# A decoder block on eight cores: the memory's key and value products two row tiles later in TensorE's order

## The edit

The 16 memory products stand behind row tiles 2 to 16 (with product 15 directly behind product 14) instead of behind row tiles 0 to 15. ScalarE's copies of their results move by two tiles as well. Products, slabs and data are the same.

```diff
@@ def pe(e): for t in range(NT):
                     pe_rows(e, 0, t, NCH, A, W)
                     if t >= 2:
                         pe_turn(e, 0, t - 2)
-                    if t == 0:
+                    if t == 2:
                         e.wait_ge(*mem_in.past())
-                    if t < 16:
-                        pe_memory(e, t)
+                    if t >= 2:
+                        pe_memory(e, t - 2)
+                pe_memory(e, NT - 2)
                 for k, (dc, b) in enumerate(q_order):
                     pe_q(e, 0, dc, b)
@@ def act_norm(e, ln): for t in range(NT):
                         act_cast(e, ln, t - 1)
                     if t >= 2:
                         act_turned(e, ln, t - 2)
-                    if ln == 0 and 1 <= t < 17:
-                        act_memory(e, t - 1)
+                    if ln == 0 and t >= 3:
+                        act_memory(e, t - 3)
+                if ln == 0:
+                    act_memory(e, NT - 3)
+                    act_memory(e, NT - 2)
                 act_cast(e, ln, NT - 1)
                 act_turned(e, ln, NT - 2)
                 act_turned(e, ln, NT - 1)
```

## What the kernel has to compute

```python
mix = _hybrid_mixer(x, ...)                      # ends in einsum('bsc,cd->bsd', mixed, w_out)
x = _layer_norm(ALPHA * x + mix, ln1_g, ln1_b)
xa = _memory_cross_attention(x, mem, xa_wq, xa_wkv, xa_wo)
x = _layer_norm(ALPHA * x + xa, ln2_g, ln2_b)
ff = _conv_ffn(x, ...)
x = _layer_norm(ALPHA * x + ff, ln3_g, ln3_b)

def _memory_cross_attention(x, mem, wq, wkv, wo):
    q = _heads(jnp.einsum('bsd,dc->bsc', x, wq), 4, 256)
    kv = jnp.einsum('bmd,dc->bmc', mem, wkv)     # does not depend on x
    k, v = jnp.split(kv, 2, axis=-1)
    ...
    p = jax.nn.softmax(logits, axis=-1)
    o = jnp.einsum('bhqm,bhmd->bhqd', p.astype(v.dtype), v)
    return jnp.einsum('bsc,cd->bsd', _merge(o), wo)
```

## Baseline

| | |
|---|---|
| time, median of 3 | 1460.73 us (1458.98 to 1462.63) |
| the profiled execution's own time; span of its slowest core | 1460.42 us; 1458.9 us |
| spans of the 8 cores | 1440.7 to 1458.9 us |
| busy, share of the span | TensorE 93%, ScalarE 63%, VectorE 62%, GpSimd 22% |
| stretch of the row tiles on TensorE, core 0 | 700.8 to 795.2 us |
| idle before L1505 (memory keys), until a slab landed | 8.6 us |
| idle before L1548 (queries), until a slab landed | 13.5 us |
| idle before L1535 (turns), until a cast ended | 0.8 us |
| ScalarE's square of one tile (L1650); cast (L1662); copy into XT (L1669) | 1148; 1055; 1010 ns |
| VectorE's residual sum of half a tile (L1779); its steps L1795 and L1803 | 684; 1278 and 1283 ns |

### One profiled run, no edit

The page is one execution under the profiler, slowest core; times in us unless marked ns, Lnnn a source line. Parts: engine busy times, 40 slices in busy tenths (PEclk is TensorE's granted clock), DMA queues, the critical chain, the costliest instruction groups (busy, mean ns, idle before and its releaser), DMA issues.

```text
span 1458.9 us, 34290 instructions; the slowest of 8 cores (1440.7 to 1458.9 us)
## 1 busy us (share of the span) xinstructions
PE 1359.0 (93%) x10837; PEld 773.7 (53%) x10837; DVE 898.1 (62%) x1771; ACT 926.4 (63%) x1601; POOL 327.1 (22%) x365
## 2 busy tenths in 40 slices
PE   2899999999999999999599699999999999989997
PEld 1566656656665666655255354445555555544443
DVE  1665565566556746752477154997888888844444
ACT  0268876898879988999277135787666666631111
POOL 1202121234222421220111000004454444520000
PEclk8999999999999999997799899999999999999999
DMA  9263323622361533120664510233333333312332
GB/s 147 46 101 60 59 47 72 110 38 53 60 110 31 88 60 56 34 47 15 146 159 117 101 30 16 87 131 88 51 63 53 61 59 52 65 52 87 116 115 101
DMA packets 29819, 108.75 MB, mean 75 GB/s; under 512 B 3560, under 2 KB 3944, under 8 KB 24400
## 3 DMA queue, kind: packets, MB, share of 16 engines
q0 software_dynamic: 19696, 69.61, 28.7%
q1 hardware_dynamic: 9952, 36.95, 7.2%
HBM read 159.37 MB, written 16.78 MB: 121 GB/s over the span
## 4 chain that ended last, share of the span: by engine, by line
PE 43%; ACT 2%; DMA 2%; issue 2%; DVE 2%; ACTq 0%; POOLq 0%; POOL 0%; DVEq 0%
PE ps L1593 21%; PE ps L1525 15%; PE ps L1548 4%; DMA at_WU<-wslab 2%; PE ps L1577 1%; ACT at_junk L1650 1%; PE ps L1559 1%; DVE at_y L1779 1%; ACT at_xb L1662 1%; PE ps L1535 0%; PE ps L1570 0%; PE ps L1509 0%; PE ps L1505 0%; ACT at_XT L1669 0%; DVE at_st L1783 0%
## 5 line engine op out<-in xcount | busy, mean ns | idle before, releaser
L907 ACT ACTIVATE sb_PT<-ps,sb_Bk 128x512 bf16<-128x512 f32 (+3 forms) x640 | 374.3, 662 | 68.5 <-PE ps L624 58.0
L1593 PE MATMUL ps<-at_XT,at_WU 128*128 128x413 bf16 (+1 forms) x1760 | 309.1, 338 | 0.9 <-DVE at_TA L1847 0.9
L1593 PEld LDWEIGHTS ps<-at_XT,at_WU 128*128 128x128 bf16 x1760 | 171.5, 98 | 137.4 <-issue 1.3
L1494 POOL TENSOR_TENSOR at_H<-at_TG,at_TA 128x411 bf16<-128x411 f32 (+1 forms) x110 | 116.4, 1058 | 252.7 <-ACT at_TG L1739 252.6
L1847 DVE SCALAR_TENSOR_TENSOR at_TG<-ps,sb_pp,at_TG 128x411 f32<-128x411 f32 (+1 forms) x220 | 140.8, 640 | 51.4 <-ACT at_TG L1731 51.4
L1525 PE MATMUL ps<-at_WD,at_H 128*128 128x512 bf16 x704 | 155.1, 384 | 4.7 <-POOL at_H L1494 4.7
L710 PE MATMUL ps<-sb_WA,at_xb 128*128 128x256 bf16 x1024 | 124.6, 276 | 21.0 <-DMA sb_WA<-winA 18.5
L1847 DVE SCALAR_TENSOR_TENSOR at_TA<-ps,sb_pp,at_TA 128x411 f32<-128x411 f32 (+1 forms) x220 | 139.8, 635 | 5.3 <-ACT at_TA L1731 5.3
L651 PE MATMUL ps<-sb_V,sb_PT 128*128 128x65 bf16 x2368 | 136.1, 198 | 7.2 <-ACT sb_PT L907 4.2
L651 PEld LDWEIGHTS ps<-sb_V,sb_PT 128*128 128x128 bf16 x2368 | 107.5, 100 | 54.9 <-issue 30.8
L624 PE MATMUL ps<-sb_QT,sb_KT 64*128 64x512 bf16 (+3 forms) x640 | 126.1, 384 | 0.8
(11 more groups left out here) (225 smaller groups left out, 2035.2 us busy)
## 6 DMA issues: line engine op xcount, KB each, us to landing
at_xb<-xP POOLq DMA_DIRECT2D x32, 1024.0 KB, 10.5
at_WU<-wslab POOLq DMA_DIRECT2D x68, 256.0 KB, 4.3
at_xin<-xn SPq DMA_DIRECT2D x16, 512.0 KB, 3.7
x2s<-at_X SPq DMA_DIRECT2D x16, 512.0 KB, 2.6
at_xo_in<-x2s SPq DMA_DIRECT2D x16, 512.0 KB, 4.2
out<-at_xo SPq DMA_DIRECT2D x16, 512.0 KB, 3.5
at_WD<-w_down POOLq DMA_DIRECT2D x22, 256.0 KB, 4.1
sb_WB<-winB POOLq DMA_DIRECT2D x4, 1024.0 KB, 18.9
```

The costliest lines, as they stand in the source:

```text
L907: e.activation(out=PT[no % NPT][:, 0:512 - off], in_=ps[sring.of.get((t, x), 0)][:, 0:512 - off], func=AF.Exp, scale=0.125, bias=Bk[j][:, ...
L1494: e.tensor_tensor(out=H[:, i, 411 * j:411 * j + m], in0=TG[k][:, 0:m], in1=TA[k][:, 0:m], op=ALU.mult).then_inc(*gated(i, j))
L1593: mm = e.matmul(ps[k][:, 0:w], WU[n % 4][:, c, :], XT[:, c, 411 * j:411 * j + w], start=(c == 0), stop=(c == NCH - 1))
```

## A guess before measuring

It took TensorE, idle 8.62 us for the first memory slab, as the bound: row tile 3 10.0 us earlier, less about 1 us for other cores and late x tiles, giving 1451.5 us, range 1448.8 to 1455.5.

## On the chip

About level: a run takes 0.41% less time than it did.

| | before | after |
|---|---|---|
| median of the device times | 1460.84 us | 1454.88 us |
| ratio after/before, 95% interval | | 0.9959 (0.9949 to 0.997) |
| span of the slowest core, profiled execution | 1458.9 us | 1452.4 us (core 0) |
| profiled execution's own time | 1460.42 us | 1453.99 us |

The kernel is 6.0 us faster (medians), by its interval 4.4 to 7.5 us. One disturbed execution on each side is left out of the ratio.

The account below looks back on a forecast made before the run.

Parts of the forecast that it names:

- 10.0 less about 1 us: Row tile 3 starts 10.0 us earlier; about 1 us off for other cores and late tiles of x.
- Row tiles 1 and 2 take over the slab's wait: Head of the stage: both tiles run in TensorE's 8.62 us idle time, at 3.62 us each, ending about 713.4 us.
- A new wait of about 1.9 us ahead of turn 0: Head of the stage: TensorE waits about 1.9 us for ScalarE's cast of tile 0, estimated to end at 715.3 us.
- The forecast's chain to tile 0's cast: VectorE from 707.6, ScalarE from 709.3 us; squares 1.15 us each, small steps 0.6 each, cast 1.05, ending at 715.3 us.
- the strongest reason for a smaller gain: Residual tiles 1, 2 land some 3 us late, turns 0, 1 stall, 6 to 7 us lost: about 1457.5 us; within 0.3%: 0.07.
- Its likeliest case: Whole kernel: 1451.5 us, with about 1 us taken off for the other cores and late tiles of x.
- The earlier end of the row tiles reaches the end of the kernel: After row tile 16: next weights' load and second query slab start 10 us earlier, and everything behind shifts.
- The two products left over: After row tile 16: two memory products, about 0.9 us each, fall into TensorE's idle time before the second query slab.

Follow-up runs that it names:

- the far end alone moved: Kernel before the change, with only memory products 14 and 15 moved behind row tile 16: 1459.28 us, ratio 0.999 (0.9981 to 0.9999).

## Looking back

### Why the prediction was right on the direction and high on the size

The forecast was 1451.5 us, 9.3 us faster (its terms, 10.0 less about 1 us, give 9.0), range 1448.8 to 1455.5 us, with 0.92 on faster by over 0.3%. Measured: 1454.88 us, 6.0 us faster (ratio 0.9959), near the upper end of the range.

**Main cause of the gain.** TensorE stood idle at the head of the stage until the first memory slab (the weights of the first memory product) had landed, 8.62 us on the slowest core and 4.73 to 8.61 us on the others, while row tiles 1 and 2 were ready. The change puts their 7.08 us of work there, and row tile 3 starts 19.14 instead of 25.61 us after the first row tile. With products one row tile later, and not two, the kernel took 1456.55 us, 4.4 of the 6 us; with products 14 and 15 alone moved behind the last row tile it took 1459.28 us, 1.7 us faster (interval 0.1 to 2.8 us). By subtraction about 4.3 us of the gain are the head's; the head was not changed alone.

**Row tiles 1 and 2 take over the slab's wait: right.** They ran at the high clock at 3.54 us each (forecast 3.62), and no wait for a slab is left at the head on any core.

**A new wait of about 1.9 us ahead of turn 0, TensorE's transposition of tile 0: the step that was mis-sized.** It measured 4.60 us on core 0 (1.56 to 4.98 us over the cores). The forecast's chain to tile 0's cast had no wait for x tile 1, the input rows that VectorE adds to tile 1; VectorE was free for it at 709.66 us, and it landed at 712.6 us. VectorE ends tile 0 only behind tile 1's residual sum, and ScalarE casts tile 0 only behind tile 1's square, so that lateness of 2.97 us reached TensorE in full. With the residual of tiles 1 to 3 taken from data already there, the wait was 1.37 us (1.6 us as the mean of the cores, against 3.6) and the kernel took 1452.17 us: about the forecast's size. So most of the wait was the x tile's; 1.37 us of it stay with the engines' order. It is this order, too, that makes tile 0 wait for tile 1's x tile; an order in which both engines end tile 0 first was not tried. The forecast did name late x tiles as the strongest reason for a smaller gain, and put their full price at 6 to 7 us, for about 3 us at each of turns 0 and 1; turn 0 did come 3 us late, turn 1 waited only 0.45 us on core 0 (up to 1.68 us elsewhere). Its likeliest case took off about 1 us, for this and the other cores together.

**Why the x tile was late.** It was in flight together with the memory and the four slabs. With those issued only once x tile 1 had landed, it landed 6.85 us after the first row tile's start on core 0 and not 12.81 us. In the kernel before, the same lateness was there and cost nothing: x tile 1 took 11.7 us from issue to landing, in the changed kernel 11.9 us, with the memory and the slabs held back 5.5 us, but before, tile 1 was multiplied only at 716.5 us. The Trainium skill (DMA: Bandwidth & Descriptors, Issuing engines are not separate DMA queues) says the same: transfers started by different engines run on the same 16 DMA engines and interleave; the trace agrees, with those engines busy all of 705 to 720 us. How much of it was the core's own loads and how much its neighbour's stays open, as the run held both back. The trace of the kernel before held the 11.7 us that the forecast needed.

**The clock after the wait: left out of the forecast.** After 4.60 us of idling the granted clock fell: 0.81 as the mean of 715 to 720 us, where 1.00 is 2.4 GHz and the low level is 1.2 GHz. The first product took 1.48 instead of 1.04 us and row tile 3 4.89 instead of 3.62 us, together 1.7 us. This cost was left at nothing. On cores 1, 3, 5 and 6, whose waits were 3.01, 2.94, 2.86 and 1.56 us, both ran at full speed (1.03 and 3.62 us). The length of the wait does not decide it alone: without the late x tiles, core 0 waited 1.37 us for the cast and 0.74 us for the slab, and its first product took 1.86 us (granted clock 0.69 as the mean of 715 to 720 us).

**The sum on core 0.** Row tile 3 was to start 15.6 us after the first row tile (716.4 less 700.8); it started after 19.14 us. Turn 0 came 3.0 us later than forecast, which is the x tile's 2.97 us, and from there to row tile 3 it took 0.5 us more, 0.4 us of it the slow product; then the slow row tile and a wait of 0.45 us at turn 1 cost 1.7 us. Of the 10.0 us some 5 went so, and the load of the next weights started 4.85 us earlier in the stage (89.61 against 94.46 us), 4.74 us as the mean of the cores.

**The earlier end of the row tiles reaches the end of the kernel: right in the main.** The queue loads the next weights when the last row tile is done and the second query slab behind them; from that load to the slab it was 20.58 us before and 21.16 us after on core 0, but 18.95 and 20.30 us as the mean of the cores. So of the lead of 4.85 us 4.3 us were left at the slab on core 0, and of the mean of 4.74 us 3.4 us; why the load took longer stays open. The two products left over fell into the wait, as said.

**Where the stage does not account for the gain.** The two profiled spans of core 0 differ by 6.5 us: 4.3 us between the first row tile and the second query slab, 1.0 us ahead of this stretch (it began at 699.82 instead of 700.79 us) and 1.3 us behind it. The change touches nothing in these last two, and the median of the times fell by 6.0 us (4.4 to 7.5 us), so some 1.7 us of it are not traced to a step; the interval's lower end would leave next to none. That the measured time lies inside the range owes something to this: the lead at the slab alone would give about 1456.5 us on core 0 (an estimate, 1460.84 less 4.3 us).

### What to carry to other kernels

Work that is ready belongs in front of work that waits for a transfer; but each tile put there makes its own inputs due earlier, here by some 10 us (row tile 1 started 5.8 instead of 15.7 us after the first row tile), into the very burst that made the wait. Before counting the whole wait as gain, list what the pulled-forward work's consumers need and when it lands in the trace with no slack: a transfer that ended no wait before may end the next one. And read a row that starts late only because its producer was late as an upper bound for the transfer's landing, not as its landing: the table of transfers has the time from issue to landing, 11.7 us here, also where nobody waited.

### What the runs showed of the hardware

The head's wait is not the same on all cores, and it goes by who starts first in a pair (0 and 1, 2 and 3, 4 and 5, 6 and 7). Each core's times count from its own first instruction, so "first" supposes that the two began together, which no trace shows. In the kernel before, the core of each pair that entered the stage first waited 5.41, 5.48, 4.73 and 5.51 us for its slab, the other one 8.62, 8.46, 8.42 and 8.61 us; their starts were 1.8 to 6.3 us apart. With the far end alone moved it was the same in all four pairs (5.39, 5.16, 5.84, 6.79 against 7.93, 8.91, 10.05, 10.35 us). In both runs all four of the longer waits are the later core's; as the time is that of the slowest core, these are the waits to look at. That the two share a path to memory fits this and was not tried by itself. The Trainium skill (DMA: Bandwidth & Descriptors, Bandwidth) says that with both cores of a memory domain streaming each gets about half of the domain's bandwidth; no run here measured that, and which cores form a domain is here only inferred from the waits.
